# Moving the second transposes of the next item's rows behind the last inner unit's transposes, in a split mixture-of-experts item

### What is the reference?

```python
def expert_block(args):
    e, tok, gt = args
    xb = hf[tok]                        # rows of this block's tokens, 1024 wide
    g = xb @ w_gate[e] + b_gate[e]
    u = xb @ w_up[e] + b_up[e]
    g = jnp.minimum(g, SWIGLU_LIMIT)
    u = jnp.clip(u, -SWIGLU_LIMIT, SWIGLU_LIMIT)
    act = (u + 1.0) * (g * jax.nn.sigmoid(g * SWIGLU_ALPHA))
    y = act @ w_down[e] + b_down[e]
    return y * gt[:, None].astype(y.dtype)
```

### What does the change do?

Two lines move within `split_item` on TensorE: the wait for `s_seen` and `row_transposes(1)` stood behind `transposes(2)`, before the down products, and now stand behind `transposes(3)`, between `down(2)` and `down(3)`. No other engine's program changes.

```diff
@@ -2382,13 +2382,13 @@
                 transposes(0)
                 transposes(1)
                 transposes(2)
-                pe.wait_ge(s_seen, j + 1)
-                row_transposes(1)
                 pe.wait_ge(s_wk[2], 16 * e + 16)
                 pe.wait_ge(s_aTm, UNIT * j + 3)
                 for k in range(3):
                     down(k)
                 transposes(3)
+                pe.wait_ge(s_seen, j + 1)
+                row_transposes(1)
                 down(3).then_inc(s_d03, 1)
                 pe.wait_ge(s_wk[3], 16 * e + 16)
                 pe.wait_ge(s_aTm, UNIT * j + 5)
```

### What did one profiled run look like?

One profiled execution on the slowest core, in us unless ns is written; L12 is line 12 of the kernel. 1 busy time (PEld: TensorE's weight loads), 2 busy tenths in 40 slices (PEclk: granted clock), 3 DMA queues, 4 the chain that ended last, 5 costly groups with the idle time before them and its releaser, 6 DMA issues.

```text
span 2144.7 us, 35535 instructions
## 1 busy us (share of the span) xinstructions
PE 2068.9 (96%) x11420; PEld 902.3 (42%) x11421; DVE 1227.0 (57%) x2403; ACT 646.2 (30%) x1252; POOL 565.2 (26%) x513
## 2 busy tenths in 40 slices
PE   8999999995999999999998999999999999999997
PEld 6547677453333343333333333333333333344343
DVE  3322899486674564467363636637643576566753
ACT  2000888122322332222223223322313122233332
POOL 3181124223322222121132122221213122132223
PEclk9999999996999999999999999999999999999998
DMA  8000200128759777678969686785989868777774
GB/s 303 20 37 13 108 1 1 60 108 322 256 192 312 255 260 272 240 257 306 326 217 357 257 298 248 240 280 203 312 314 373 309 228 291 251 259 258 254 258 190
DMA packets 151905, 485.11 MB, mean 226 GB/s; under 512 B 20288, under 2 KB 37973, under 8 KB 151310
## 3 DMA queue, kind: packets, MB, share of 16 engines
q1 hardware_dynamic: 116192, 444.81, 54.8%
q0 software_dynamic: 33792, 34.66, 8.4%
q10 hardware_dynamic: 1874, 5.02, 0.6%
HBM read 461.26 MB, written 43.09 MB: 235 GB/s over the span
## 4 chain that ended last, share of the span: by engine, by line
PE 78%; DVE 13%; DMA 4%; issue 3%; POOL 1%; DVEq 1%; SPq 0%; ACT 0%; ACTq 0%; POOLq 0%
PE psum L2319 15%; PE psum L2290 14%; PE psum L2059 14%; PE psum L1731 6%; DVE x L1560 5%; PE psum L2105 5%; PE psum L1837 4%; PE psum L1870 3%; PE psum L1830 3%; PE psum L1727 2%; PE psum L2016 2%; PE psum L2046 2%; DMA weights<-in_w_down 2%; PE psum L2117 1%; PE psum L1879 1%
## 5 line engine op out<-in xcount | busy, mean ns | idle before, releaser
L787 POOL DMA_INDIRECT residual_rows<-work x184 | 332.0, 1804 | 537.7 <-ACT work L1008 483.9
L2290 PE MATMUL psum<-x,work 128*64 128x512 f32 x1472 | 330.5, 596 | 2.0 <-DVE work L1567 1.1
L2319 PE MATMUL psum<-weights,work 128*128 128x512 f32 x736 | 326.8, 597 | 0.0
L2059 PE MATMUL psum<-weights,work 128*64 128x512 f32 (+2 forms) x1536 | 299.1, 595 | 1.1 <-issue 0.6
L1560 DVE TENSOR_TENSOR x<-weights 128x2048 f32<-128x2048 f32 x92 | 206.7, 2288 | 106.4 <-PE psum L2297 67.5
L2290 PE MATMUL psum<-weights,work 128*64 128x512 f32 x1104 | 253.6, 602 | 4.0 <-DMA weights<-in_w_up 4.0
L732 POOL DMA_INDIRECT work<-normed_rows,work x47 | 52.4, 1115 | 654.5 <-PE psum L2016 498.9
L1560 DVE TENSOR_TENSOR x<-weights,x 128x2048 f32<-128x2048 f32 x92 | 208.2, 2284 | 6.0 <-DMA weights<-in_w_up 6.0
L2319 PEld LDWEIGHTS psum<-weights,work 128*128 128x128 f32 x736 | 136.8, 191 | 156.1 <-issue 154.9
L1417 DVE SCALAR_TENSOR_TENSOR work<-psum,work 128x4 f32<-128x4 f32 x47 | 7.4, 158 | 313.4 <-PE psum L2011 313.4
L2290 PEld LDWEIGHTS psum<-x,work 128*64 128x64 f32 x1472 | 101.3, 137 | 195.4 <-issue 185.0
(11 more groups left out here) (308 smaller groups left out, 2624.7 us busy)
## 6 DMA issues: line engine op xcount, KB each, us to landing
weights<-in_w_gate SPq DMA_DIRECT2D x64, 2048.0 KB, 8.4
weights<-in_w_up SPq DMA_DIRECT2D x64, 2048.0 KB, 13.6
weights<-in_w_down SPq DMA_DIRECT2D x64, 2048.0 KB, 8.1
residual_rows<-x SPq DMA_DIRECT2D x9, 512.0 KB, 2.8
normed_rows<-work ACTq DMA_DIRECT2D x9, 512.0 KB, 2.7
x<-in_x SPq DMA_DIRECT2D x8, 512.0 KB, 9.3
weights<-in_w_in SPq DMA_DIRECT2D x16, 256.0 KB, 9.3
weights<-in_w_in SPq DMA_DIRECT2D x8, 512.0 KB, 11.4
```

The lines of the kernel that those rows point to most:

```text
L787: pl.indirect_dma_start(acc_d[:, :], bass.IndirectOffsetOnAxis(dest[:, b:b + 1], 0), yrow[:, b * BLK:(b + 1) * BLK], None, bounds_check=UN ...
L2059: mm = pe.matmul(out.rearrange("p (m n) -> p m n", m=2), xT[:, k, lo:lo + cols], wgu[:, :, k, blk * BLK:(blk + 1) * BLK], start=(k == 0), ...
L2290: mm = pe.matmul(out, tokens[:, k, :], weights[:, :, k, g * BLK:(g + 1) * BLK], start=start and k == 0, stop=ends and k == 3)
L2319: mm = pe.matmul(bank(4 + h), actT[:, k, :], wdn[:, k, h * HALF:(h + 1) * HALF], start=False, stop=(k == DT - 1))
```

### How fast was the old version?

| what | value |
|---|---|
| time, median of 3 runs | 2145.11 us (2143.36 to 2146.44) |
| the profiled execution: time, span | 2146.44 us, 2144.7 us |
| TensorE (PE) busy | 2068.9 us, 96% of the span |
| VectorE (DVE) busy | 1227.0 us, 57% |
| ScalarE (ACT) busy | 646.2 us, 30% |
| GpSimd (POOL) busy | 565.2 us, 26% |
| share of PE in the chain that ended last | 78% |
| matmul records of the down products of split items (L2319) | 736, 326.8 us busy |
| matmul records of all row transposes (L2016) | 384 |

### What was predicted before the run?

TensorE was taken to bound the kernel where the change acts. Per split item 0.44 - 0.03 + 0.5, about 0.9 us, over 23 items gave about 21 us: 2166 us forecast, range 2155 to 2175.

### What happened to the run time?

Slower: a run takes 1.1% more time than it did.

The changed kernel takes 2169.62 us (2168.52 to 2170.57), against 2145.45 us of the kernel before (2143.36 to 2146.44): a ratio of 1.0111, 95% interval 1.01 to 1.0123. It is slower by about 24 us.

The account below looks back on a forecast made before the run.

Parts of the forecast that it names:

- The old place was free: Behind the second unit's transposes, TensorE waits for ScalarE's second hidden copy anyway; removing the 0.44 us row transposes saves some 0.03 us.
- The new place is paid in full: Behind the last unit's transposes, the four row transposes cost TensorE their whole 0.44 us per split item.
- way to a faster kernel: Old place no wait, 0.44 us regained; batching beside last unit's transposes saves 0.1 us per item: 2142 us, chance faster 0.03.
- ScalarE's late hidden copy: Row copy and bias choice delay ScalarE's last hidden copy until 1135.9; TensorE waits about 0.5 us before the remaining down products.
- the case that ScalarE is not late: In split items, only the row transposes count and ScalarE catches up in time: 2155 us.
- Nothing outside the split items: The forecast sum counts only loss inside the 23 split items, about 0.9 us each, with no term for what follows.

### Why was the prediction right, and where it missed?

**The old place was free: right.** The prediction said that the row transposes filled a wait of TensorE for ScalarE's second hidden copy, so that taking them away would save 0.03 us of their 0.44. The first down product came 0.91 us after the second unit's transposes instead of 0.94. With three of the four transposes left out at the old place, the kernel took 0.9992 (0.9982 to 1.0002) of the time before, and a split item took 15.79 us, against 15.80.

**The new place is paid in full: right.** There TensorE has products ready, so four transposes cost 0.43 us an item. With the row transposes behind the first down product, where ScalarE is not made late, the kernel took 1.0053 (1.0035 to 1.0071) of the time before. That is about 0.43 x 23 = 10 us, and it was lost at both of the places tried where TensorE doesn't wait. The prediction's way to a faster kernel needed two things: that the old place was no wait, and that the row transposes save 0.1 us beside the last unit's. Neither held. From the start of the row transposes to the next down product it is 0.43 us beside the last unit's transposes and 0.44 us alone, behind the first down product.

**ScalarE's late hidden copy: the mechanism right, its size too small.** ScalarE has the row copy (0.60 us) and the bias choice (1.14 us) ahead of the last hidden copy. They used to be done before the last unit was transposed; now they begin after it. The prediction had the hidden copy end 2.84 us after the start of the last unit's transposes, and it ended after 2.75. It had TensorE wait about 0.5 us, and the last five down products got longer by 0.61 us. The step that was mis-sized is this term. TensorE's products (PE) and their weight loads (PEld) around the wait, with ScalarE's hidden copy (L1039), in the changed kernel:

```profile
1141.29 1.88 PE L2319 MATMUL psum<-weights,work 128*128 128x512 f32 x4
...
1142.15 0.19 PEld L2319 LDWEIGHTS psum<-weights,work 128*128 128x128 f32 x1 [0.24 <-issue]
...
1143.02 0.37 ACT L1039 ACTIVATE work<-psum 128x256 f32<-128x256 f32 x1
...
1143.51 0.30 PEld L2319 LDWEIGHTS psum<-weights,work 128*128 128x128 f32 x2 [1.17 <-issue]
1143.54 7.11 PE L2319 MATMUL psum<-weights,work 128*128 128x512 f32 x16 [0.37 <-ACT work L1039]
```

A product is two records. In the undisturbed stream of before, 20 records last 8.75 us and a single one 0.59 us, so they start (8.75 - 0.59) / 19 = 0.4295 us apart. Four of them put the next product at 1141.29 + 1.72 = 1143.01. It started at 1143.54, 0.53 us late and 0.15 us after the end of the hidden copy, a step that the prediction left out. The 16 records then last 7.11 us, where 15 such distances and a last record make 7.03: after the stop the stream lost another 0.08 us. The term is 0.11 us above the forecast 0.5, which is 0.11 x 23 = 2.5 us, most of the difference between the 2166 us forecast and the 2169.6 measured. With only ScalarE's last hidden copy put ahead of the other two, and the transposes left at the new place, the kernel took 2154.68 us and the last five down products 8.68 us again; the prediction had 2155 us for the case that ScalarE is not late. With only the bias choice put behind the hidden copy, it took 2156.0 us, and the split items were as short. So the row copy, which the prediction counted with the choice, doesn't delay TensorE by itself.

In mid-stream the weight load of a product lies under the product ahead of it: the load at 1142.15 is done at 1142.34, and its product starts at 1141.29 + 3 x 0.43 = 1142.58. The first load behind the wait began at 1143.51, its product at 1143.54, so nothing had been loaded ahead. The Trainium skill, "TensorE: Matmul & The Clock Gate", section "Step-by-step: what each phase is for", says that the engine pulls weight loads ahead of the matmuls in flight, when the row groups don't conflict or when the load goes to the background weight buffer. This trace agrees in mid-stream, where the loads lie under the product ahead; it doesn't show by which of the two. That the missing head start makes the 0.08 us was not tested.

**Nothing outside the split items: right, though not argued.** The prediction's sum has no term for what follows an item, and it gives no reason for that. The gather of the next rows and the transfer of the next down weights started later (the gather 1.72 us after the start of the last unit's transposes, where it used to start 4.17 us ahead of it), but the stretches between the split items sum to 1139.9 us before and 1139.1 us after. With the hidden copy put first and the gather as late as in the change, it was 1139.0 us.

The main cause, outright: the change takes work off TensorE at the one point where TensorE waits for ScalarE, and puts it where it doesn't wait (0.43 us an item, 10 us in all), at a point where ScalarE's program then has the row copy and, behind it, a 1.14 us bias choice ahead of the hidden copy on which the last four down products depend (0.61 us an item, 14 us in all). The split items grew by 1.03 us on average, in 23 items 23.7 us of the 24 measured.

### What carries over to other kernels?

Work that fills a wait is free, as the row transposes were at their old place; before it is moved, find out whether the place that it leaves would be idle and whether the one it goes to is not. When a producer's instruction moves, its consumer's program moves with it: look at what stands behind it there in program order, since a short, unrelated instruction in between can become the new wait. A move like this one is to be made in both programs or in neither; with ScalarE's order mended the loss was still 10 us, and of the three places measured only the old one loses nothing.

### What did the runs show that I had not expected?

The idle time printed for TensorE understates such a stop. It printed 0.37 us ahead of the last down products, where the starts show them 0.53 us late and the stretch 0.61 us longer. With one transpose left at the old place it printed none ahead of the first down product, though three transposes less changed nothing there. The records of matmuls overlap (each 0.59 us long at a distance of 0.43), so 0.16 us of this stop, 0.53 - 0.37, is covered by the record ahead of it. The distance between starts is the better measure.
